# Turning the last head's normed rows inside the branch gate's first product, with the weight remainder ahead of their scaling

### Which function is being tuned?

```python
o_lf, _ = _gla_scan(ql, kl, vl, lfl, s_f)
o_lb, _ = _gla_scan(_flip(ql), _flip(kl), _flip(vl), _flip(lbl), s_b)
...
br_c = (_rmsnorm(gla_o, gla_g_l).reshape(b_, t_, GLA_DV) * jax.nn.silu(z_gla)) @ w_br_gla_l
g_a, g_b, g_c = jnp.split(jax.nn.sigmoid(mg + b_gate_l), N_BRANCH, axis=-1)
return (g_a * br_a + g_b * br_b + g_c * br_c) @ w_out_l
```

### What does the change do?

On TensorE, the turns of the last head's normed rows are no longer issued ahead of the gate's products, but after slot 0 of the first of them, through a new argument `after` of `cols_product`. The wait for the scaled rows (`g_normed`) is replaced by its tally alone. On VectorE, the remainder of the last slot comes ahead of `gla_gains` instead of behind it. No work is added or taken away.

```diff
                 gla_roots()
                 gla_rows()
+                lo(1)
                 gla_gains(GH - 1)
-                lo(1)
                 T.next(gemm_step, (GH + 1) * SLOTS)
...
-            def cols_product(groups, rhs, width, b0=0, ready=None, wcols=BLK):
+            def cols_product(groups, rhs, width, b0=0, ready=None, wcols=BLK, after={}):
...
                         last.then_inc(gemm_step, 1)
+                    if slot in after:
+                        after[slot]()
...
                 columns(GH, 3, 0)
                 columns(GH, 3, 1)
-                gla_rows()
-                pe.wait_ge(g_normed, T.next(g_normed))
                 pe.wait_ge(*outside(GH, 3))
...
-                def gated(b):
+                def gated(b, within={}):
                     for n in range(2):
-                        cols_product(4, AT, tq)
+                        cols_product(4, AT, tq, after={} if n else within)
                     for n in range(2):
                         cols_product(4, BT, tq, ready=b)
 
-                gated(branch_ready())
+                gated(branch_ready(), {0: gla_rows})
+                T.next(g_normed)
```

### What did one profiled run look like?

How to read it: one execution, slowest core, us unless ns; L and a number is a source line. 1 busy time by engine, 2 the same in 40 slices (tenths; PEclk the granted TensorE clock), 3 DMA queues, 4 the chain that set the end, 5 groups by cost and what they waited for, 6 DMA issues and landing times.

```text
span 2427.5 us, 34541 instructions
## 1 busy us (share of the span) xinstructions
PE 2301.8 (95%) x13618; PEld 2029.9 (84%) x13618; DVE 1514.7 (62%) x2774; ACT 971.3 (40%) x1533; POOL 34.1 (1%) x37
## 2 busy tenths in 40 slices
PE   7899999999999999999978999999989989889997
PEld 6788888789889899978866888888879889759997
DVE  6879996779995466554354534653465665456665
ACT  5564454565444434332223321222245434234343
POOL 0000000000000000000000000000001000000000
PEclk9899998999998999999978999999999999899999
DMA  5347864347763311123310333333222224305552
GB/s 182 93 158 240 263 204 147 114 132 245 256 213 128 96 44 36 36 71 96 83 31 0 96 96 96 97 96 103 79 79 63 62 63 155 96 9 174 173 183 105
DMA packets 177240, 284.65 MB, mean 117 GB/s; under 512 B 9460, under 2 KB 66932, under 8 KB 176824
## 3 DMA queue, kind: packets, MB, share of 16 engines
q1 hardware_dynamic: 174976, 276.60, 36.7%
q10 hardware_dynamic: 2104, 5.85, 0.7%
HBM read 281.37 MB, written 1.05 MB: 116 GB/s over the span
## 4 chain that ended last, share of the span: by engine, by line
PE 75%; DVE 13%; DVEq 4%; ACT 4%; issue 3%; DMA 1%; ACTq 0%; SPq 0%
PE bank L1858 20%; PE bank L1859 20%; PE bank L1860 20%; DVE WLO L920 3%; PE bank L2063 1%; PE bank L2480 1%; PE bank L2236 1%; PE bank L2235 1%; PE bank L2500 1%; PE bank L2298 1%; DVEq L1336 1%; DMA RAW<-in_e_w_in 1%; DVE ARENA L1333 1%; ACT WHI L464 1%; PE bank L2322 1%
## 5 line engine op out<-in xcount | busy, mean ns | idle before, releaser
L920 DVE TENSOR_TENSOR WLO<-RAW,WHI 128x1024 fp32r<-128x1024 f32 (+2 forms) x500 | 582.4, 1171 | 510.0 <-ACT WHI L464 497.1
L464 ACT ACTIVATE WHI<-RAW 128x1024 fp32r<-128x1024 f32 (+2 forms) x500 | 506.8, 1017 | 904.1 <-PE bank L1860 865.0
L1858 PE MATMUL bank<-ATH,WHI 128*128 128x256 f32 (+1 forms) x2032 | 660.8, 325 | 8.5 <-DVE ARENA L1473 2.1
L1859 PE MATMUL bank<-ATL,WHI 128*128 128x256 f32 (+1 forms) x2032 | 653.9, 322 | 0.0
L1860 PE MATMUL bank<-ATH,WLO 128*128 128x256 f32 (+1 forms) x2032 | 653.8, 322 | 0.0
L1858 PEld LDWEIGHTS bank<-ATH,WHI 128*128 128x128 f32 x2032 | 388.8, 191 | 41.7 <-DVE ARENA L1586 2.3
L1860 PEld LDWEIGHTS bank<-ATH,WLO 128*128 128x128 f32 x2032 | 388.7, 191 | 28.6
L1859 PEld LDWEIGHTS bank<-ATL,WHI 128*128 128x128 f32 x2032 | 388.9, 191 | 28.1
L1858 PE MATMUL bank<-WHI,ATH 128*128 128x512 f32 (+2 forms) x996 | 359.3, 361 | 10.7 <-DVE WLO L920 7.4
L1859 PE MATMUL bank<-WLO,ATH 128*128 128x512 f32 (+2 forms) x996 | 353.5, 355 | 0.0
L1860 PE MATMUL bank<-WHI,ATL 128*128 128x512 f32 (+2 forms) x996 | 353.2, 355 | 0.0
(11 more groups left out here) (284 smaller groups left out, 2567.9 us busy)
## 6 DMA issues: line engine op xcount, KB each, us to landing
RAW<-in_w_in SPq DMA_DIRECT2D x192, 512.0 KB, 3.6
RAW<-in_w_ff SPq DMA_DIRECT2D x128, 512.0 KB, 4.7
ARENA<-in_w_ada SPq DMA_DIRECT2D x64, 384.0 KB, 4.8
RAW<-in_o_w_in SPq DMA_DIRECT2D x24, 512.0 KB, 3.9
RAW<-in_e_w_in SPq DMA_DIRECT2D x16, 512.0 KB, 4.8
RAW<-in_w_ple_gate SPq DMA_DIRECT2D x16, 512.0 KB, 4.1
RAW<-in_w_br_gla SPq DMA_DIRECT2D x16, 512.0 KB, 3.6
RAW<-in_w_br_attn SPq DMA_DIRECT2D x16, 512.0 KB, 3.5
```

What stands on the lines that cost most here:

```text
L464: nc.scalar.activation(WHI[:, slot, 0:n], RAW[:, slot, 0:n], ACT.Copy).then_inc(hi_split, 1)
L920: V.tensor_tensor(WLO[:, slot, 0:n], RAW[:, slot, 0:n], WHI[:, slot, 0:n], ALU.subtract).then_inc(lo_split, 1)
L1858: mm(o, ah, bh, start=start, stop=False, skip_group_check=free)
L1859: mm(o, ah, bl, start=False, stop=False, skip_group_check=free)
```

### How fast was the old version?

| what | before |
|---|---|
| time, median of 3 runs | 2431.46 us |
| time of the profiled execution | 2429.52 us |
| its span in the profile | 2427.5 us |
| mean granted clock of TensorE | 0.967 |
| TensorE busy | 2301.8 us (95%) |
| VectorE busy | 1514.7 us (62%) |
| ScalarE busy | 971.3 us (40%) |
| chain of waits that ended last | PE 75%, DVE 13%, DVEq 4%, ACT 4%, issue 3%, DMA 1% |

### What happened to the run time?

The kernel needs nearly the same time, 0.28% less.

The changed kernel takes 2425.49 us, the median of 22 runs (2421.17 to 2430.22), against 2431.53 us for the kernel before in 22 runs. By the medians that is 6.0 us less. The ratio is 0.9972, with a 95% interval from 0.9964 to 0.9979, which is between 5.1 and 8.8 us less. The profiled execution has a span of 2424.7 us against 2427.5 us, only 2.8 us less, so the gain has to be looked for in the two stretches, not in the spans.

What follows compares the result with a forecast made beforehand. TensorE was taken to bound both stretches, except where it waits for VectorE at the recurrence's end. Layer 0's 2.2 us plus layer 1's 5 us made 7.2, lowered to about 6.5 us: 2425.0 us, range 2421.5 to 2429.5.

Steps and rivals of the forecast that it cites:

- Layer 0, 2.2 us less idle time: Layer 0, end of recurrence: slot 0 overfills the 1.85 us wait, the 1.06 us wait goes, 0.8 us remains; about 2.2 us gained.
- the turns come 4 us later: Layer 0: turns, sigmoids of z and scaling come about 4 us later; VectorE's idle time in `gate_z` should absorb it.
- Layer 1, the waits, 3.6 us: Layer 1, end of recurrence: 24 matmuls, about 2.9 us, fill the 3.39 us wait; with the 0.75 us, about 3.6 us.
- Layer 1, the clock at 1.0 where it was 0.5, some 2 us: Layer 1, behind the filled wait: TensorE runs at full clock instead of 0.50, some 2 us more.
- Layer 1, VectorE's chain of remainders, products and splits: Layer 1, before BT's products: VectorE's second split comes 5 us earlier, not 5.6; TensorE waits about 3 us instead of 2.2.
- The clock in the later wait, 0.7 us taken off: Layer 1, wait ahead of BT's products: the clock may fall as it lengthens; 7.2 us lowered to about 6.5 us.
- The strongest way to the other side: Layer 0's 4 us delay reaches BT's products, layer 1's clock falls in the later wait; about 2436 us, no separate chance given.

### Why was the prediction right?

The forecast was 2425.0 us, 6.5 us below before; the kernel takes 2425.49 us, 6.0 us below. The main cause is that TensorE no longer stands idle at the end of the recurrence. Before, it stood for VectorE's norming of the last head's rows and for their scaling, 1.85 + 1.06 us in layer 0 and 3.39 + 0.75 us in layer 1, and in layer 1 it came out of this at a granted clock of 0.5. BT's products below are those of the normed rows times silu(z), which follow the two gate products. With one slot's matmuls in the first wait and no second one, layer 0 is 2.4 us and layer 1 5.9 us shorter up to the first BT product, of which 1.5 us are given back by a new fall of the clock: 6.8 us by the traces, 6.0 by the times (5.1 to 8.8).

- **Layer 0, 2.2 us less idle time.** Right: idle time ahead of the gate's first product and behind the turns fell from 2.91 to 0.69 us, and the stretch by 2.4 us. The forecast also said that the turns come 4 us later and that VectorE absorbs this; that was right as well: the scaling began 6.8 us behind the norming instead of 2.4, the first weight remainder behind that came some 3 us later, but the wait at the BT products stayed 1.47 us.
- **Layer 1, the waits, 3.6 us.** Right: 4.14 us became 0.47, 3.7 us less. The turns inside the stream cost TensorE 0.3 us less besides, which the forecast did not have.
- **Layer 1, the clock at 1.0 where it was 0.5, some 2 us.** The mechanism was right, the size somewhat low. With 24 matmuls put into the first wait of the kernel before and nothing else changed, the clock stayed at 1.0 behind the turns and the time from the turns to the first BT product was 2.6 us shorter. In all five profiles with matmuls in the first wait the clock stayed at 1.0 there, and in all three with the 3.39 us idle it fell. I had sized the fall by a 5 us window; it lasted about 7 us. Of the 5.9 us that the stretch became shorter, 3.7 us came from the first waits, 0.3 us from the turns and 2.6 us from the clock, and 0.7 us went to the longer later wait.
- **Layer 1, VectorE's chain of remainders, products and splits.** The forecast said that this chain sets the start of the BT products, 5 us earlier where TensorE would allow 5.6, with a wait of 3 us for 2.2. The wait is 2.88 us for 2.21, and the start 5.9 us earlier where TensorE alone would have allowed 6.5. With four of VectorE's multiplications (1.43 us) left out the start moved by 0.67 us and the wait came back to 2.22 us: this chain is the limit by just that much. The forecast did not say what the chain itself starts from: VectorE waits 2.33 us for a high part of the weights, which ScalarE writes only behind its eight sigmoids of z, and has no wait from there to the second split of BT. No run shortened ScalarE's part.
- **The clock in the later wait, 0.7 us taken off.** This is the term that was mis-sized the most: it cost 1.5 us. I treated it as something that may happen. It happened in every profile in which the earlier fall was gone or shorter, at waits of 2.21 to 2.88 us, with 1.7 us of clock lost each time. The kernel before has the same wait of 2.21 us and no fall behind it, in two profiles. So what was saved by filling the first wait came partly from a cost that only moved. Layer 1's stretch gave 0.9 us more than forecast, and this term took 0.8 us more; that the two cancel, and the sum came out within half a microsecond, is luck.
- **What the forecast left open.** It did not say what VectorE's new order, the remainder of the last weight slot ahead of the scaling, is worth. With the old order put back in the changed kernel, it took 2423.46 us, 0.9966 of before (0.9953 to 0.9978), and in both layers the distance from the gate's first product to the first of BT is the same to 0.01 us: it is worth nothing here, since TensorE did not wait for that remainder in either order. Taking only the wait for the scaled rows out of the kernel before gave 0.9996 (0.9987 to 1.0005), and filling only the first wait of layer 1 with matmuls whose result nobody reads 0.9999 (0.999 to 1.0008). Neither makes up the 6.0 us: it takes useful work in the first wait. With the change in layer 1 alone, the trace gives 4.4 us, but the kernel took 2429.65 us, 0.9987 of before (0.9973 to 1.0001), so the times do not settle how the gain splits by layer.

The strongest way to the other side was 2436 us: the turns' delay passes whole to BT's products in layer 0, and the clock falls in the later wait of layer 1. It did not come about in its main part: layer 0's delay did not reach the BT products. Its second part, the fall of the clock in the later wait, did.

TensorE was at one of two levels throughout these stretches: 1.00, or 0.50 in every whole microsecond inside a fall. The Trainium skill, page "TensorE: Matmul & The Clock Gate", Part 1, says that the ratio is binary, half or full rate; the trace agrees. The same part says that at the start of a kernel the number of matmuls run at the lower level varies between executions of one kernel. The traces show such a variation: in the first 60 us, where all eight profiles run the same instructions, four lost no clock, two 1.7 us and two 3.4 us. Further on, two profiles of the kernel before lost the same clock behind the same waits, 3.42 and 3.41 us, and none behind the later one, but its executions as a whole vary, from a mean granted clock of 0.962 to one of 0.970. The two profiles are also the two that lost 1.7 us near the start, so they may be two like executions. How often the long fall occurs in this kernel is not shown, and the clock's share of the gain, 2.6 us won and 1.5 us given back, rests on the profiled executions. The length of a fall varies in untouched stretches too: at about 840 us seven profiles lost 3.4 us of clock and one 1.7 us. So the 1.7 us of clock lost behind the first wait when the wait of 0.75 us was taken out, instead of 3.4, may be the kernel's or the execution's.

### What carries over to other kernels?

Where an engine stands for a short serial chain and its next work needs nothing of that chain, put a piece of that work, about as long as the chain, ahead of the dependent step; pick the piece by the length of the wait in the profile. Price an idle stretch of TensorE with the clock behind it, but look at the next wait downstream too: in this kernel a fall that was avoided at one wait came, at half its length, at the next, and filling the first with useless matmuls left only 1.2 us by the trace and nothing that the times could show. When a gain of 6 us is claimed in a kernel of 2400, compare distances between two events in both traces, not spans: the spans differed by 2.8 us only, since untouched stretches took 4.0 us longer in one of them.

### What did the runs show of the hardware?

- The clock lost in a fall behind these waits was either 1.7 us (3.4 us at 0.5) or 3.4 us (6.8 us at 0.5) in all eight profiles (two of the kernel before, one of the kernel after, five of variants of them), nothing between. The long one came behind 3.39 us idle, 0.66 us of turns and 0.75 us idle, in two profiles; with the last 0.75 us gone, the short one, in one profile. In stretches that no variant touches, one place can lose either: at about 840 us it was 3.4 us in seven profiles and 1.7 us in one, at about 1300 us it was 1.7 us in seven and 3.4 us in one. Behind the later wait the short one cost 1.5 us of time each time, since matmuls of 256 columns start 0.12 us apart at 1.00 and 0.21 us apart at 0.50.
- A wait of 2.21 us, the one ahead of BT's products in layer 1, was followed by no fall in the two profiles of the kernel before, where the long fall had ended some 20 us ahead. A wait of 2.21 or 2.22 us there was followed by a short one with the first wait filled with matmuls, with the wait for the scaled rows taken out, and with less work for VectorE in the changed kernel. In layer 0, TensorE idled 1.85 us, turned for 1.09 us and idled 1.06 us with no fall at all. So in these profiles the length of a wait alone does not say whether the clock falls behind it. Whether the kind and density of the matmuls ahead, the place of the wait in time, or what differs from one execution to the next decides was not tried and stays open.
- The second profile of the kernel before repeats the first to 0.01 us in the waits, and to 0.1 us in the clock lost in each of the four untouched parts (35.84 and 35.85 us up to 1040 us, 15.77 and 15.71 us at the end), although the times of this kernel spread from 2426 to 2439 us. Other executions differ: up to 1040 us, where all eight profiles run the same instructions, the clock lost lies between 30.7 and 39.3 us.
